# Expert weights of a mixture stage: gate and up laid out by partition, loaded in one transfer of 16 KB runs

## The chip, the cores and the metric

The kernel runs on one core of a Trainium2 chip. The metric is device time in microseconds (us) of one execution. TensorE (PE) multiplies matrices, VectorE (DVE), ScalarE (ACT) and GpSimd (POOL) work on tiles, and SyncE (SP) issues most of the transfers. Each core has 16 DMA engines, which serve the transfers of all issuing engines.

## The reference, cut to what matters

One layer of an encoder for 1024 new frames and 64 frames of a second stream (1088 tokens, width 1024). After attention and a layer norm each token goes to two of 32 experts:

```
t = h.reshape(-1, shp[-1])
...
hid = jax.nn.silu(jnp.einsum('td,edf->tef', t, w_g)) * jnp.einsum('td,edf->tef', t, w_u)
y = jnp.einsum('tef,efd->td', hid * gate[..., None], w_d)
```

`gate` is zero for all but two experts of a token. `w_g` and `w_u` are (32, 1024, 256) in float32, `w_d` is (32, 256, 1024). Each expert thus has 1 MB of gate, 1 MB of up and 1 MB of down weights.

## The kernel before

Five stages follow one another: input projection (to about 330 us), attention, output projection with routing (to about 820 us), the experts (to about 1175 us), and the final layer norm. The engines run separate programs, written by hand and ordered by semaphores; nothing reorders them.

**Routing** writes a list of token numbers and gate values per expert into `list_d` in DRAM. The expert stage works on 128 rows per expert, and rows without a token are skipped. It runs over 32 experts, in two groups of 16 (`TABS`). The list is read back into the tile `tab` in quarters of four experts (`PART`), the first group's four quarters all at once ahead of the stage, the second group's quarters one by one within it.

**One expert** passes through the engines as follows. GpSimd gathers its rows from `h_d` into `hg` (L2004; four buffers). TensorE turns them (L744), ScalarE copies them to `hgT`, VectorE computes the rest `hgTl`. ScalarE rounds the weights `wgu` to `whi` in four parts (L1148 through the helper `copy`; `round_gu`), VectorE makes the rest `wlo` (L1812). TensorE does 24 matmuls for gate and up (L1092), ScalarE the silu (L1417), VectorE the product `hid` (L1819), TensorE turns it and multiplies with `wdn` (L1112). ScalarE and VectorE scale half of the result each into `y` (L1148 and L1832; two buffers), and GpSimd scatters `y` to `pair_d` in DRAM (L2011).

**ScalarE's order** in a step is: silu of expert s-2, copy of the rows of s-1, half of the rounding of s, `y` of s-3, the other half. `y` waits until the scatter of two experts before has landed (`y_s`). **GpSimd's order** is: gather s, which waits for the list quarter (`tab_s`), then scatter s-6. **SP's order** (`refill`, `load_lists`) is, in the first group and in the second alike: load gate and up of expert s once the gate/up matmuls of expert s-4 have freed the slot (four slots), then load the down weights of expert s-2. In the second group, before every fourth `refill`, it loads one quarter of the list (L695). SP's transfers go through one hardware queue (q1) in order; the gathers and scatters go through GpSimd's (q0). Experts 0 and 1 are loaded during attention, 2 and 3 during the end of routing, 4 to 31 within the stage.

The gate and up weights lie in DRAM as in the reference, so a partition's tile (8 blocks of 512 values) is filled in runs of 256 values:

```
def load_gu(s, e):
    for c, name in ((0, "w_exp_gate"), (FE, "w_exp_up")):
        sp.dma_start(wgu[s][:, :, c:c + FE], a[name][0, bass.ds(e, 1)].rearrange(
            "a (k p) f -> p (a k) f", p=P)).then_inc(gu_s[s], 16)
```

Of the kernel before, what the change touches and what calls it, by code (L numbers as in the profile page):

```python
# [29 lines left out]
P = 128  # L30
D = 1024
KD = D // P
# [20 lines left out]
NE = NG * EPG  # L53
FE = 256
NEG = -3.0e38
SLOTS = 4
# [149 lines left out]
def need(eng, sem, value):  # L206

    if not isinstance(value, int) or value > 0:
        eng.wait_ge(sem, value)


def build(nc, a, out):
    with ExitStack() as ctx:  # L213
# [3 lines left out]
        def sem(name):  # L217
            return ctx.enter_context(nc.semaphore(name))
# [19 lines left out]
        wgu, wdn = [None] * SLOTS, [None] * SLOTS  # L238
# [178 lines left out]
        gu_s = [sem(f"gu_s{s}") for s in range(SLOTS)]  # L417
# [19 lines left out]
        def used(g, s, ring, per):  # L437

            return (g * (TABS // ring) + s // ring + 1) * per
# [24 lines left out]
        def _(sp):  # L464
# [51 lines left out]
                             qT[:, :, 0:R]).then_inc(late_s, 16)  # L516

            def load_gu(s, e):
                for c, name in ((0, "w_exp_gate"), (FE, "w_exp_up")):
                    sp.dma_start(wgu[s][:, :, c:c + FE], a[name][0, bass.ds(e, 1)].rearrange(  # L520
                        "a (k p) f -> p (a k) f", p=P)).then_inc(gu_s[s], 16)

            def load_dn(s, e):
                sp.dma_start(wdn[s][:], a["w_exp_down"][0, bass.ds(e, 1)].rearrange(
# [2 lines left out]
            def load_expert(e):  # L527
                load_gu(e, e)
                load_dn(e, e)
# [14 lines left out]
            for c, (c0, n) in enumerate(ZC):  # L544
                sp.dma_start(w_inr[:, :, c0:c0 + n], w3[:, :, c0:c0 + n]).then_inc(win_s[c], 16)
                if c in (0, 3):
                    k = (0, 3).index(c)
# [150 lines left out]
            def refill(g, s):  # L698

                e = g * TABS + s  # L700
                sp.wait_ge(S["gu_made"], e - SLOTS + 1)
                load_gu(s % SLOTS, (g % GROUPS) * TABS + s)
                if isinstance(g, int) and s < SLOTS + 2:
                    return
                sp.wait_ge(S["dn_made"], e - 2 - SLOTS + 1)
                load_dn((s - 2) % SLOTS, (g % GROUPS) * TABS + s - 2 if s >= 2 else ((g + 1) % GROUPS) * TABS + TABS + s - 2)
# [439 lines left out]
        def _(act):  # L1146
            def copy(dst, src, scale=None):
                return nc.scalar.activation(dst, src, ACT.Copy, scale=1.0 if scale is None else scale)  # L1148
# [254 lines left out]
            def round_gu(g, s, parts):  # L1403

                e, w = g * TABS + s, s % SLOTS
                if 0 in parts:
                    act.wait_ge(gu_s[w], used(g, s, SLOTS, 32))
                    need(act, S["gu_made"], e - 1)
                for c in parts:
                    k = slice(c * KD // GU_PARTS, (c + 1) * KD // GU_PARTS)  # L1410
                    copy(whi[s % 2][:, k, :].bitcast(F32R), wgu[w][:, k, :]).then_inc(S["whi_made"], 1)
# [14 lines left out]
            def body4(g, first, steps=range(TABS)):  # L1426
                for s in steps:
                    if during(s, TURN + 1, first):
                        silu(g, s - TURN - 1)
                    if during(s, TURN, first):  # L1430
                        rows_copy(g, s - TURN)
                    if during(s, 0, first):
                        round_gu(g, s, (0, 1))
                    if during(s, TURN + 2, first):
                        y_copy(g, s - TURN - 2)
                    if during(s, 0, first):
                        round_gu(g, s, (2, 3))
# [622 lines left out]
def rope_table():  # L2060
# [3 lines left out]
    for r in (ROPE, ROT):  # L2064
# [3 lines left out]
    return np.concatenate(cols, 1).astype(np.float32)  # L2068


_OUTS = [("y_prompt", (1, SEQ, D)), ("y_sample", (1, DEC, D)),
         ("new_ckv_p", (1, 1, SEQ, KVR)), ("new_kpe_p", (1, 1, SEQ, ROPE)),
         ("new_dk_p", (1, 1, SEQ, HD, 2 * DD)), ("new_dv_p", (1, 1, SEQ, HD, VD)),
# [25 lines left out]
```

## Time and profile before

| | |
|---|---|
| median of 3 runs | 1235.47 us (1232.34 to 1237.25) |
| the profiled execution | 1229.9 us |
| its span, first to last instruction | 1228.1 us |
| mean granted TensorE clock | 0.947 of 2.4 GHz |
| TensorE busy | 1082.7 us (88%) |
| VectorE, ScalarE busy | 652.2 us (53%), 479.9 us (39%) |
| gate and up loads | 64 of 1024 KB each, landing after 10.7 and 14.3 us (median) |
| down loads | 32 of 1024 KB each, landing after 13.5 us |
| moved by DMA | 203.60 MB, 162942 packets, 132464 of them from 512 B up to 2 KB |

Times in the views are in us from the span's start. A DMA share of 1 means that all 16 engines had a packet in work; it can read somewhat above 1. The time of an issue is what SP spent on it, not when the data landed. The wait behind an instruction names what came last by the profile, and can name the wrong one where several things are waited for.

### The profile page before, as it was taken

The page shows a single profiled execution, that of the slowest core. Times are in us where ns is not written, and L with a number is a line of the kernel's source. Part 1 is how long each engine was busy: PE and PEld are TensorE (multiplying, and loading weights), DVE is VectorE, ACT ScalarE, POOL GpSimd, SP SyncE. Part 2 cuts the span into 40 slices and gives each one's busy share as a digit, 9 for nine tenths or more (in the row PEclk, how much of TensorE's full clock was granted, in tenths as well). Part 3 has the DMA queues.
Part 4 walks back from the last instruction along what each step waited for, and adds up shares of the span by engine and source line. Part 5 has one row for each costly group of instructions (what it writes and reads, how often), then busy time and mean ns, then how long its engine had stood idle before and what let it go on. Part 6 is the DMA issues. An engine that isn't in the chain of part 4 may idle for free. (4 is left out here: it accounts for less than half of the span.)

```text
span 1228.1 us, 17483 instructions
## 1 busy us (share of the span) xinstructions
PE 1082.7 (88%) x6089; PEld 804.7 (66%) x6089; DVE 652.2 (53%) x1261; ACT 479.9 (39%) x997; POOL 275.1 (22%) x362
## 2 busy tenths in 40 slices
PE   5699999999859999988889999918999998999945
PEld 4588888888636666666667787716777766666622
DVE  2522222222125554566665788765777676676537
ACT  2412222222214444466663332115555464565412
POOL 0100000000003552233342333231222113213113
PEclk9899999999979999999999989957999999999977
DMA  9712222222557321052202211156999999999565
GB/s 266 231 40 74 80 88 87 87 88 79 136 121 254 83 72 50 27 167 64 64 1 75 86 56 66 65 195 204 342 364 366 356 330 341 335 334 316 198 245 199
DMA packets 162942, 203.60 MB, mean 166 GB/s; under 512 B 31472, under 2 KB 132464, under 8 KB 162864
## 3 DMA queue, kind: packets, MB, share of 16 engines
q1 hardware_dynamic: 153072, 184.70, 46.4%
q0 software_dynamic: 9792, 17.88, 4.0%
q8 instruction: 46, 0.75, 0.3%
q14 instruction: 32, 0.26, 0.1%
HBM read 172.25 MB, written 46.02 MB: 178 GB/s over the span
## 5 line engine op out<-in xcount | busy, mean ns | idle before, releaser
L1812 DVE TENSOR_TENSOR wlo<-wgu,whi 128x1024 fp32r<-128x1024 f32 x128 | 150.6, 1219 | 2.4 <-ACT whi L1148 2.0
L1602 DVE TENSOR_REDUCE nmax<-ps 128x1 f32<-128x1024 f32 (+5 forms) x144 | 98.1, 722 | 99.3 <-PE ps L911 91.5
L774 PE MATMUL ps<-w_in_sb,xT 128*128 128x512 f32 (+2 forms) x360 | 133.9, 372 | 9.8 <-DVE w_in_rest L1531 9.8
L774 PE MATMUL ps<-w_in_sb,xTl 128*128 128x512 f32 (+2 forms) x360 | 128.7, 358 | 0.0
L1148 ACT ACTIVATE whi<-wgu 128x1024 fp32r<-128x1024 f32 x128 | 127.9, 1056 | 0.0
L774 PE MATMUL ps<-w_in_rest,xT 128*128 128x512 f32 (+2 forms) x360 | 127.8, 355 | 0.0
L895 PE MATMUL ps<-hk,hq 64*128 64x512 f32 (+4 forms) x416 | 88.1, 525 | 40.0 <-ACT pr L1276 27.1
L1112 PE MATMUL ps<-wdn,hidT 128*128 128x512 f32 x256 | 115.5, 594 | 7.8 <-DVE hidT L1825 7.8
L1276 ACT ACTIVATE pr<-ps,nmax 128x1024 f32<-128x1024 f32 (+5 forms) x144 | 101.7, 712 | 30.7 <-DVE nmax L1602 29.8
L1092 PE MATMUL ps<-whi,hgT 128*128 128x512 f32 x256 | 104.6, 409 | 5.2 <-DVE hgTl L1803 5.2
L1955 POOL TENSOR_TENSOR rsum<-psums,const 128x2 f32<-128x2 f32 (+1 forms) x72 | 56.6, 786 | 227.5 <-ACT pr L1276 227.5
L1092 PE MATMUL ps<-wlo,hgT 128*128 128x512 f32 x256 | 102.1, 399 | 0.0
L1092 PE MATMUL ps<-whi,hgTl 128*128 128x512 f32 x256 | 101.4, 396 | 0.0
L1148 ACT ACTIVATE pT<-ps 128x512 f32<-128x512 f32 (+1 forms) x80 | 36.1, 462 | 121.2 <-PE ps L744 121.1
L774 PEld LDWEIGHTS ps<-w_in_sb,xT 128*128 128x128 f32 x360 | 69.0, 192 | 21.2 <-DVE w_in_rest L1531 10.5
L1112 PEld LDWEIGHTS ps<-wdn,hidT 128*128 128x128 f32 x256 | 46.2, 190 | 54.9 <-issue 53.5
L895 PEld LDWEIGHTS ps<-hk,hq 64*128 64x128 f32 (+1 forms) x416 | 35.1, 186 | 67.1 <-issue 39.6
L774 PEld LDWEIGHTS ps<-w_in_rest,xT 128*128 128x128 f32 x360 | 69.0, 192 | 11.6 <-issue 2.2
L774 PEld LDWEIGHTS ps<-w_in_sb,xTl 128*128 128x128 f32 x360 | 68.9, 191 | 9.4
L744 PE MATMUL ps<-const,pr 128*128 128x128 f32 (+2 forms) x468 | 69.1, 281 | 2.8 <-DVE pr L1615 1.6
L2004 POOL DMA_INDIRECT hg<-h_d,tab x32 | 36.0, 1124 | 151.8 <-PE ps L744 78.5
L1899 POOL TENSOR_SCALAR ms<-ss 128x2 f32<-128x2 f32 (+1 forms) x9 | 5.0, 560 | 288.1 <-ACT junk L1163 288.1
(198 smaller groups left out, 2085.5 us busy)
## 6 DMA issues: line engine op xcount, KB each, us to landing
wgu<-in_w_exp_gate SPq DMA_DIRECT2D x32, 1024.0 KB, 10.7
wgu<-in_w_exp_up SPq DMA_DIRECT2D x32, 1024.0 KB, 14.3
wdn<-in_w_exp_down SPq DMA_DIRECT2D x32, 1024.0 KB, 13.5
yy<-pair_d SPq DMA_DIRECT2D x8, 1024.0 KB, 12.4
w_in_raw<-in_w_in SPq DMA_DIRECT2D x3, 2048.0 KB, 10.7
x_in<-in_x_prompt SPq DMA_DIRECT2D x8, 512.0 KB, 3.5
w_raw<-in_w_out SPq DMA_DIRECT2D x1, 4096.0 KB, 13.1
xr<-in_x_prompt SPq DMA_DIRECT2D x8, 512.0 KB, 3.6
```

What stands on the lines that cost most here:

```text
L744: return pe.transpose(ps[0:n, bank, col:col + R], src, const[0:R, C_ID:C_ID + R])
L774: mm = pe.matmul(ps[:, bank, 0:n], x[p][:, k, :].bitcast(F32R), w[:, k, c0:c0 + n].bitcast(F32R), start=k == 0 and i == 0, stop=k == KD - ...
L895: mm = pe.matmul(ps[0:R, a.bank(m, c), 0:k1 - k0], hq[a.hp][half, q], hk[a.hp][half, k0:k1], start=True, stop=a.diff and (a.last or c < a. ...
L1092: mm = pe.matmul(ps[:, p, :], x[:, k, :].bitcast(F32R), wt[:, k, :].bitcast(F32R), start=k == 0 and n == 0, stop=k == KD - 1 and n == 2)
L1112: mm = pe.matmul(ps[:, 5 + half, :], hidT[p][:, k, :], wdn[w][:, k, 512 * half:512 * (half + 1)], start=k == 0, stop=k == 1)
L1148: return nc.scalar.activation(dst, src, ACT.Copy, scale=1.0 if scale is None else scale)
L1276: nc.scalar.activation(pr[a.p][m][0:R, 0:a.keys], sc, ACT.Exp, bias=nmax[a.p][0:R, m:m + 1], accum_out=psums[a.p6][0:R, m:m + 1]).then_inc ...
L1602: v.tensor_reduce(nmax[a.p][0:R, m:m + 1], sc, AX.X, ALU.max, negate=True).then_inc(S["max_done"], 1)
L1812: v.tensor_tensor(wlo[w][:, k, :].bitcast(F32R), wgu[w][:, k, :], whi[s % 2][:, k, :], ALU.subtract).then_inc(S["wlo_made"], 1)
L1899: ch(g.tensor_scalar(tmp, src, inv, eps, ALU.mult, ALU.add))
L1955: ch(g.tensor_tensor(r[0:R, 0:2], s[0:R, :], const[0:R, C_INV:C_INV + 2], ALU.pow))
L2004: g.indirect_dma_start(hg[s % AHEAD][:], None, h_d, bass.IndirectOffsetOnAxis(ap=tab[:, s, 0:1], axis=0), bounds_check=TOK - 1, oob_is_err ...
```

## The change

On the host the gate and up weights of an expert are put side by side and transposed to (expert, partition, 4096 values), in the order in which the tile holds them. The two loads with 1024 runs of 1 KB each become one load with 128 runs of 16 KB. Tile, slots and the rounding stay; the semaphore counts one load instead of two.

```diff
             def load_gu(s, e):
-                for c, name in ((0, "w_exp_gate"), (FE, "w_exp_up")):
-                    sp.dma_start(wgu[s][:, :, c:c + FE], a[name][0, bass.ds(e, 1)].rearrange(
-                        "a (k p) f -> p (a k) f", p=P)).then_inc(gu_s[s], 16)
+                sp.dma_start(wgu[s][:].rearrange("p k f -> p (k f)"), a["w_gu"][bass.ds(e, 1)].rearrange(
+                    "a p f -> p (a f)")).then_inc(gu_s[s], 16)
...
                 if 0 in parts:
-                    act.wait_ge(gu_s[w], used(g, s, SLOTS, 32))
+                    act.wait_ge(gu_s[w], used(g, s, SLOTS, 16))
                     need(act, S["gu_made"], e - 1)
...
+def gate_up_rows(gate, up):
+
+    w = np.concatenate([np.asarray(gate)[0], np.asarray(up)[0]], axis=2)
+    return w.reshape(NE, KD, P, 2 * FE).transpose(0, 2, 1, 3).reshape(NE, P, KD * 2 * FE)
+
+
...
+    given["w_gu"] = gate_up_rows(given.pop("w_exp_gate"), given.pop("w_exp_up"))
```

SP's program changes throughout the expert stage; one place is the passage from the first group to the second, around the first list quarter. `wgu` and `wdn` are the weight slots, `tab` is the list, `more` holds the number of passes. Before, SP's rows there are:

```order
L520 DMA wgu_203<-in_w_exp_gate 128x8x256 [waits gu_made]
L520 DMA wgu_203<-in_w_exp_up 128x8x256
L524 DMA wdn_55<-in_w_exp_down 128x2x1024 [waits dn_made]
L713 TENSOR_LOAD more [waits swp_done]
L713 ISA x2
L714 UNCONDITIONAL_BRANCH
L714 ISA
L695 ISA [waits y_s0,y_s1]
L695 ISA
L695 DMA tab<-list_d 128x16
```

And with the change:

```order
L519 DMA wgu_203<-in_w_gu 128x4096 [waits gu_made]
L523 DMA wdn_55<-in_w_exp_down 128x2x1024 [waits dn_made]
L712 TENSOR_LOAD more [waits swp_done]
L712 ISA x2
L713 UNCONDITIONAL_BRANCH
L713 ISA
L694 ISA [waits y_s0,y_s1]
L694 ISA
L694 DMA tab<-list_d 128x16
```

One DMA is gone ahead of the list; the order of the rest and the waits are the same, and line numbers are one lower.

## Rows read from the trace of the kernel before

**Rows 1.** Busy us by stretch: PE, PEld, DVE, ACT, POOL, PEclk, DMA share, GB/s.

```profile
860.00:980.00 120.00, 120.00 (x503) 83.90 (x502) 84.83 (x94) 69.04 (x94) 28.09 (x23) 1.00 1.02 357
980.00:1140.00 160.00, 151.69 (x627) 104.79 (x627) 108.33 (x121) 88.58 (x122) 36.76 (x30) 1.00 0.98 330
```

**Rows 2.** ScalarE's timeline, expert stage: start, us, instruction, idle before and releaser.

```profile
863.39 0.38 ACT L1417 ACTIVATE sil<-ps 128x256 f32<-128x256 f32 x1 [3.12 <-PE ps L1092]
...
973.86 0.38 ACT L1417 ACTIVATE sil<-ps 128x256 f32<-128x256 f32 x1 [3.08 <-PE ps L1092]
...
984.17 0.69 ACT L1148 ACTIVATE y<-ps,tab 128x512 f32<-128x512 f32 x1 [6.84 <-DMA pair_d<-y,tab]
...
986.65 0.37 ACT L1417 ACTIVATE sil<-ps 128x256 f32<-128x256 f32 x1
...
995.60 0.38 ACT L1417 ACTIVATE sil<-ps 128x256 f32<-128x256 f32 x1 [3.23 <-PE ps L1092]
...
1165.06 0.39 ACT L1417 ACTIVATE sil<-ps 128x256 f32<-128x256 f32 x1 [4.93 <-PE ps L1092]
```

**Rows 3.** ScalarE's waits, 835 to 1180: us in total, times, longest.

```profile
ACT y L1148 <- DMA pair_d<-y,tab: 31.4, 4, 9.0
```

**Rows 4.** GpSimd's timeline, 950 to 1020.

```profile
950.73 1.17 POOL L2011 DMA_INDIRECT pair_d<-y,tab  x1 [4.25 <-issue]
974.75 1.01 POOL L2004 DMA_INDIRECT hg<-h_d,tab  x1 [22.85 <-PE ps L744]
976.07 1.02 POOL L2011 DMA_INDIRECT pair_d<-y,tab  x1 [0.30 <-issue]
...
1018.15 1.02 POOL L2004 DMA_INDIRECT hg<-h_d,tab  x1 [23.21 <-DMA tab<-list_d]
```

**Rows 5.** SP's waits for a free slot: 843 to 945, then 945 to 1135.

```profile
SPq L520 <- PE ps L1092: 59.2, 10, 16.8
...
SPq L520 <- PE ps L1092: 0.3, 1, 0.3
```

**Rows 6.** SP's timeline at 375 and at 955: start, us of the issue.

```profile
375.54 0.59 SPq L638 DMA_DIRECT2D w_raw<-in_w_out  x1
376.17 0.58 SPq L520 DMA_DIRECT2D wgu<-in_w_exp_gate  x1
...
955.85 1.41 SPq L520 DMA_DIRECT2D wgu<-in_w_exp_gate  x1
957.29 3.50 SPq L520 DMA_DIRECT2D wgu<-in_w_exp_up  x1
960.83 4.01 SPq L524 DMA_DIRECT2D wdn<-in_w_exp_down  x1
966.46 0.37 SPq L695 DMA_DIRECT2D tab<-list_d  x1
```

**Rows 7.** Stretches of one kind of transfer, and one without; columns as above.

```profile
382.00:384.00 2.00, 2.00 (x24) 1.25 (x22) 0.72 (x1) 0.30 (x1) 0.00 (x0) 1.00 1.02 418
...
388.00:390.00 2.00, 2.00 (x22) 1.28 (x18) 1.07 (x4) 1.47 (x6) 1.32 (x2) 1.00 1.11 357
390.00:392.00 2.00, 2.00 (x18) 1.08 (x14) 0.50 (x3) 0.00 (x0) 1.92 (x3) 1.00 1.08 347
...
816.00:818.00 2.00, 0.64 (x2) 0.50 (x2) 1.13 (x7) 0.00 (x0) 0.97 (x1) 0.50 0.03 2
```

**Rows 8.** DMA traffic, 860 to 1140: total, then issues, count, median us to landing.

```profile
DMA packets 69292, 95.66 MB, mean 342 GB/s; under 512 B 5917, under 2 KB 59346, under 8 KB 69273
...
pair_d<-y,tab POOLq DMA_INDIRECT x27, 8.1
```

**Rows 9.** The gathers' landing times over the whole stage, from the tile `hg`.

```profile
DMA to landing us min/median/max: 4.2/7.8/9.7
```

## The prediction

> **What bounds the kernel now.** I read the busy time by stretch first, because one engine's share of the whole span mixes stages. The change touches only the loads of the expert stage, which runs from about 835 to 1175 us. There TensorE is busy for all of 120.00 us between 860 and 980 and for 151.69 of 160 us between 980 and 1140, while the DMA share is 1.02 and 0.98 [rows 1]. So both TensorE and the DMA engines are full in the first stretch, and in the second TensorE loses time although the DMA engines are still full.
>
> ScalarE's timeline says how much TensorE loses. The silu of an expert follows its last gate/up matmul directly, so the distance between two silus is one expert's step. Expert 2's silu starts at 863.39 and expert 13's at 973.86: eleven steps in 110.47 us, 10.04 each [rows 2]. That is TensorE's own pace. From expert 2 to expert 31 (1165.06) there are 29 steps. At that pace they would take 291.2 us; they take 301.7. **The stage loses 10.4 us**, all of it after 973.86.
>
> It is lost in four places of one kind. ScalarE waits for the scatter of rows (`pair_d`) before it may overwrite `y`: four waits, 31.4 us in all, the longest 9.0 [rows 3]. In the first one `y` starts at 984.17 after 6.84 us, and it pushes back ScalarE's rounding of the next expert's weights and the silu after that [rows 2]. The two steps from 973.86 to 995.60 take 21.74 instead of 20.08, so 6.84 us of ScalarE's wait cost TensorE 1.7; the other 5.2 are covered by work that stood ahead. For all four: 31.4 less 10.4 leaves 21.0, again 5.2 each. The longest wait then costs 9.0 - 5.2 = 3.8.
>
> The scatter is late because GpSimd works in order. A gather stands before it, and that gather needs the list of its four experts (`tab`). GpSimd ends a scatter shortly after 950.73 and next works at 974.75; the delayed scatter goes out at 976.07, and the same pause stands before 1018.15, there put down to `tab` by name [rows 4]. (The view names TensorE at 974.75; but the rows it turns were done long before, and the list had been issued 8.3 us earlier.) The list is late because SP issues it, in order, behind the weights, and SP is held by a full queue. Until 945 SP waited 59.2 us in ten waits for TensorE to free a slot; from 945 to 1135 it waited 0.3 us once [rows 5]. Just before the list the gate, up and down issues took 1.41, 3.50 and 4.01 us, and the list went out at 966.46 [rows 6]. An issue without a queue in front took 0.58 us at 376.17 [rows 6].
>
> **The change, part by part.**
>
> *Transfer time.* Gate and up weights are 2.10 MB per expert. Where they flow alone as 1 KB runs, at 388 to 392 us, the rate is 357 and 347 GB/s at a DMA share of 1.11 and 1.08 [rows 7]; I know that they flow there from the issue order, 4 MB of `w_raw` at 375.54 and then the gate load [rows 6]. At 352 that is 5.96 us. No row shows 16 KB runs. The ends: no gain from longer runs (5.96 us), or the rate of the nearest rows, 4 KB runs of `w_raw` at 382 to 384, 418 GB/s [rows 7], which gives 5.02 us. A loss is not excluded either, and is a rival below. I take 418, since 4 KB is the nearest length and the step from 1 to 4 KB goes upward. That saves 0.94 us of DMA time per expert.
>
> *Whether the DMA engines then keep up.* Between 860 and 1140 they moved 95.66 MB for 27 experts [rows 8], 3.54 MB each. At the first stretch's 357 GB/s that is 9.92 us, at the second's 330 it is 10.7, beside TensorE's 10.04. Less 0.94 it is 9.0 to 9.8: below TensorE's step at both ends. The queue in front of SP then no longer grows.
>
> *The list.* SP may load expert 15's weights once expert 11's gate/up is done, at about 973.86 - 2 x 10.04 = 953.8. With short issues the list follows within some 3 us, before 957 in place of 966.46. In front of it in the queue lie one expert's gate, up and down weights, 3.15 MB or 7.5 us at 418 GB/s, and some 0.4 MB of gathered and scattered rows, about 1 us. It lands around 965, against 974.75 now: 9 to 10 us earlier. The worst of the four places needs 3.8 us, so all four disappear with a reserve of about 5 us.
>
> *Row moves between the long runs.* Gathers and scatters share the DMA engines. A load has 128 runs, 8 for each of 16 engines; 16 KB at 418/16 GB/s takes 0.63 us, so one load can stand in front of a row move for at most 5.0 us. Gathers land in 4.2 us at best and 7.8 in the middle [rows 9], scatters in 8.1 [rows 8]. A scatter has from one `y` to the next of the same buffer, two steps: the delayed one, sent near 966, would be wanted at 984.17 - 6.84 = 977.3, or 982.5 with the 5.2 us of cover. 966 + 8.1 + 5.0 = 979. I cost this at nothing, covered by those steps; without the cover it would be up to 5 us in each of four places, 20 us.
>
> *At nothing.* SP issues 32 DMAs fewer and SP ends no chain of this stage once it is on time. ScalarE's wait counts to 16 instead of 32 and the same weights arrive. The loads of experts 2 and 3 end earlier, but by 816 the DMA share is 0.03 already [rows 7] and TensorE is then waiting for routing. The end after 1175 loads `yy`, which is not touched. TensorE's granted clock is 1.00 in the stretch and stays there.
>
> **Sum.** 1229.9 us of the profiled execution (span 1228.1 and 1.8 around it) less 10.4 gives 1219.5. The profiled execution lies 5.6 below the median of the runs, 1235.5; taken from that, the forecast is **1225 us**.
>
> **Rivals.**
>
> *No change: it is not the run length that limits.* Then the rate stays near 352 GB/s, the queue stays full, the list lands at 974.75 and the time stays at 1235. Speaking for it: the DMA share in the stage is already at 1. Against: 418 GB/s for 4 KB runs on the same core [rows 7]. A weaker form is likelier, where the list comes only some us earlier because it still lies behind 3.15 MB, and half of the 10.4 us remains: 1230. The Trainium skill ("DMA: Bandwidth & Descriptors", Where 436 GB/s comes from) says that for transfers between HBM and SBUF the HBM side, about 358 GB/s per core, binds. By that rule gate and up would still need 5.9 us and the time would stay at 1235; the 418 GB/s row speaks against it here.
>
> *Slower, by turns on the DMA engines.* Place: gathers and scatters beside a gate/up load. If each row waits for a whole 16 KB run, row moves land up to 5.0 us later; if the list doesn't come earlier at the same time, each of the four waits loses its full 5.0: 4 x 5.0 = +20, 1255 us. It decides from the point at which the row moves are later by more than the list is earlier. For it: gathers already take 7.8 us against 4.2 at best. Against: only 8 runs per engine and step. The Trainium skill ("DMA: Bandwidth & Descriptors", Queues, rings and completion order) says that an engine takes turns between queues packet by packet, which points this way.
>
> *Slower, by the long transfers themselves.* If 16 KB to one partition moves below 352 GB/s, the stage becomes DMA-bound: 28 loads, at 300 GB/s 1.03 us more each, +29, 1264 us. Nothing in the trace points to it but that no such run is there.
>
> **How the numbers follow.** The forecast, all or nearly all of the 10.4 us, has 0.64. No change has 0.08, the weak form 0.14, row moves 0.08, slower long transfers 0.06. A measurement of this kernel can tell about 0.5%, 6 us, from no change; the forecast is 0.8%. Faster by more than that: 0.66, from the forecast and a little of the weak form; within: 0.21; slower: 0.13. The range starts at 1218, since the unprofiled runs may lose more in the same four places than the profiled one did (they are up to 7 us longer), and reaches to 1240, the whole of no change; the slower cases are left out.
>
> **What would show it.** Right: SP again waits for TensorE throughout the stage, and issues in it take well under 1 us; the list goes out about 3 us after its turn; the four waits of `y` for `pair_d` are gone; TensorE is busy in all of 980 to 1140; the steps are 10.04 us from expert 2 to 31; the DMA share falls to some 0.9. Wrong: a DMA share still at 1 with lower GB/s (the long transfers themselves), or gathers and scatters landing in 13 us with the waits of `y` still there (turns), or lists early and the waits unchanged (then my chain is wrong).

## The result and the profile after

The changed kernel takes **1224.64 us** (median of 7 runs, 1220.77 to 1226.51), the kernel before 1232.34 on the same chip (7 runs, 1230.76 to 1237.25): ratio 0.993, 95% interval 0.9912 to 0.9948, so 6 to 11 us faster. The profiled execution of the changed kernel took 1224.64 us, span 1222.8, granted clock 0.942.

First the stage in two stretches (columns as in [rows 1]):

```profile
860.00:980.00 120.00, 120.00 (x504) 83.88 (x502) 85.82 (x97) 70.88 (x96) 29.20 (x24) 1.00 0.96 367
980.00:1140.00 160.00, 158.67 (x668) 111.38 (x667) 113.63 (x127) 92.95 (x127) 37.22 (x29) 1.00 0.91 347
```

Against [rows 1], TensorE's idle time between 980 and 1140 fell from 8.3 to 1.3 us, and the DMA share from 1.02 and 0.98 to 0.96 and 0.91, while more was moved: 367 and 347 GB/s against 357 and 330.

SP's waits from 843 to 1135 (us in total, times, longest), and its timeline at the first list quarter, which answer to [rows 5] and [rows 6]:

```profile
SPq L519 <- PE ps L1091: 256.4, 28, 16.2
```

```profile
955.69 0.33 SPq L519 DMA_DIRECT2D wgu<-in_w_gu  x1
956.06 0.43 SPq L523 DMA_DIRECT2D wdn<-in_w_exp_down  x1
958.12 0.35 SPq L694 DMA_DIRECT2D tab<-list_d  x1
```

SP now waits for TensorE in every step, and the issues at this place are not held up: 0.33 and 0.43 us in place of 1.41, 3.50 and 4.01. (The longest issue of weights in the whole execution took 1.7 us, where it was 8.4.) The list goes out 2.4 us after the weights of its step.

GpSimd's timeline, 950 to 975, answers to [rows 4]:

```profile
952.62 1.17 POOL L2010 DMA_INDIRECT pair_d<-y,tab  x1 [4.24 <-issue]
971.20 1.02 POOL L2003 DMA_INDIRECT hg<-h_d,tab  x1 [17.41 <-ACT y L1147]
```

The pause before the gather is 17.41 us instead of 22.85. (The view names ScalarE there; the list landed 12.1 us after its issue, at 970.2, 1.0 us ahead of the gather.) Counted from the silu of expert 13 (973.86 before, 975.75 now) the gather comes 4.55 us ahead of it; before it came 0.89 us behind it. The list thus landed 5.4 us earlier against the work of the stage, although it went out 10.2 us earlier on that count (966.46 - 973.86 = -7.40 before, 958.12 - 975.75 = -17.63 now).

ScalarE's timeline (as [rows 2]), and the line of its waits that answers to [rows 3]:

```profile
865.28 0.38 ACT L1416 ACTIVATE sil<-ps 128x256 f32<-128x256 f32 x1 [3.14 <-PE ps L1091]
...
1015.94 0.38 ACT L1416 ACTIVATE sil<-ps 128x256 f32<-128x256 f32 x1 [3.08 <-PE ps L1091]
...
1026.46 0.69 ACT L1147 ACTIVATE y<-ps,tab 128x512 f32<-128x512 f32 x1 [7.12 <-DMA pair_d<-y,tab]
...
1037.91 0.38 ACT L1416 ACTIVATE sil<-ps 128x256 f32<-128x256 f32 x1 [3.27 <-PE ps L1091]
...
1158.49 0.38 ACT L1416 ACTIVATE sil<-ps 128x256 f32<-128x256 f32 x1 [4.94 <-PE ps L1091]
```

```profile
ACT y L1147 <- DMA pair_d<-y,tab: 12.7, 4, 7.1
```

The 29 steps from expert 2 to 31 take 293.2 us: **the stage loses 2.0 us where it lost 10.4**. Four waits for the scatter are still there, 12.7 us in place of 31.4. Three are 1.07 to 2.40 us and cost next to nothing. The one of 7.12 us stretches its two steps to 21.97 us against 20.08: it costs the 1.9 that are left, which is 7.1 less the 5.2 us of cover. It stands where the wait of 9.0 stood before, at the second quarter of the list.

Last the DMA traffic from 860 to 1140, beside [rows 8] (total, then landing times):

```profile
DMA packets 19779, 99.49 MB, mean 355 GB/s; under 512 B 5659, under 2 KB 5659, under 8 KB 16387
...
wgu<-in_w_gu SPq DMA_DIRECT2D x26, 2048.0 KB, 11.5
wdn<-in_w_exp_down SPq DMA_DIRECT2D x28, 1024.0 KB, 15.3
pair_d<-y,tab POOLq DMA_INDIRECT x28, 11.0
hg<-h_d,tab POOLq DMA_INDIRECT x25, 11.5
tab<-list_d SPq DMA_DIRECT2D x4, 8.0 KB, 12.0
```

The scatters land after 11.0 us where it was 8.1, the gathers after 11.5 where it was 8.0: row moves have become slower beside the long runs. The list lands after 12.0. The 11.0 has a weakness: with runs of 8 and 16 KB and the lists as before, the trace has a landing for every second scatter only, those of one of the two `y` buffers. For that same half, between 930 and 1125 us, the medians are 7.8 us before and 13.6 with the change.

Outside the loop the profile of the changed kernel is slower: the silu of expert 2 comes 1.9 us later than in [rows 2], and the time from the last silu to the end is 64.3 instead of 63.0 (63.0 to 63.8 in the seven experiments). Over the nine kernels profiled in this study, none of which touches the work ahead of the stage but in the run length of four experts' weights, the first of these lies between 863.0 and 871.0, and the two extremes are both kernels whose loop ran nearly without loss. So the later start doesn't go with the loop; it reads as scatter of the executions, but no kernel here was profiled twice to show it. The 1.3 us at the end go with TensorE's clock: from 20 to 30 us after the last silu the granted clock was 0.55, where it was 0.69 before, and TensorE did 10 matmuls in 7.06 us of work there instead of 13 in 6.79. Start and end together are why the two profiles differ by 5.3 us and not by 8.5.

### The profile page after: what moved, and what is told of

Same layout as the page of the kernel before. It is cut to its first block and busy times, and to the rows that moved or that the text cites. A ratio compares the mean times of both kernels' runs of the same rounds, so it can differ in the third digit from the quotient of the medians.

```text
span 1222.8 us, 17449 instructions
## 1 busy us (share of the span) xinstructions
PE 1085.0 (89%) x6089; PEld 807.5 (66%) x6089; DVE 652.7 (53%) x1261; ACT 480.6 (39%) x997; POOL 275.3 (23%) x362
## 5 line engine op out<-in xcount | busy, mean ns | idle before, releaser
L773 PEld LDWEIGHTS ps<-w_in_rest,xT 128*128 128x128 f32 x360 | 69.1, 192 | 11.7 <-issue 2.2
L2010 POOL DMA_INDIRECT pair_d<-y,tab x32 | 43.2, 1349 | 125.9 <-DVE y L1831 110.5
## 6 DMA issues: line engine op xcount, KB each, us to landing
wgu<-in_w_gu SPq DMA_DIRECT2D x32, 2048.0 KB, 11.5
```

What stands on the lines that cost most here:

```text
L773: mm = pe.matmul(ps[:, bank, 0:n], x[p][:, k, :].bitcast(F32R), w[:, k, c0:c0 + n].bitcast(F32R), start=k == 0 and i == 0, stop=k == KD - ...
L2010: g.indirect_dma_start(pair_d, bass.IndirectOffsetOnAxis(ap=tab[:, s % TABS, 1:2], axis=0), y[s % 2][:], None, bounds_check=2 * TOK - 1, o ...
```

## The experiments

Two theories stood at first for what the change does. Theory 1 is the prediction's: shorter transfer time empties the queue, the list comes earlier, and the stage's whole loss hangs on the list. Theory 2: the loss is the DMA engines' own throughput with 1 KB runs, and the late list is only where it shows first. A third question was whether the slower row moves are the price of 16 KB runs.

In each, "loss" is the time from the silu of expert 2 to that of expert 31 less 291.2 us, from the profiled execution.

**The kernel before, lists early.** The four list quarters of the second group are loaded two experts earlier; the weights stay in 1 KB runs. (`list_d` gets rows for one more pass, which the last early load reads.)

```diff
+            def next_list(g):
+                for p in range(2):
+                    sp.wait_ge(y_s[p], ((g - 1) * TABS + PART) // 2 * 16)
+                settle(sp)
+                sp.dma_start(tab[:, 0:PART, :], list_d[...]).then_inc(tab_s[0], 16)
...
                 for s in range(TABS):
-                    if s % PART == 0:
-                        load_lists(s // PART, g)
+                    if s == TABS - LEAD:
+                        next_list(g + 1)
+                    elif (s + LEAD) % PART == 0:
+                        load_lists((s + LEAD) // PART, g)
                     refill(g, s)
```

> The kernel before, with nothing changed in the weights; only the four list quarters of the second group are loaded two experts earlier. Theory 1 (the loss of 10.4 us hangs on the list that lands late): the waits of y for pair_d go from 31.4 us to near 0, TensorE is busy in all of 980 to 1140, and the time falls by 8 to 10 us to about 1223. Rival (the DMA engines are simply full, the list is only where it shows): the lists land early, but the waits move to the weights (whi waiting for wgu) or stay at y, and the time falls by less than 3 us.

Measured: 1229.51 us (12 runs) against 1231.75 (20 runs), ratio 0.9973 (0.9952 to 0.9994). Loss 5.75 us. ScalarE waits no longer for `pair_d`, but for weights; its longest waits for data from 835 to 1180:

```profile
ACT whi L1160 <- DMA wgu<-in_w_exp_up: 39.6, 13, 8.5
```

And the stage's second stretch:

```profile
980.00:1140.00 160.00, 156.34 (x648) 108.56 (x647) 109.08 (x122) 89.98 (x123) 37.70 (x29) 0.99 0.99 334
```

An early list alone brings under half of the loss, and 2.2 us of time (0.7 to 5.9), where theory 1 expected 8 to 10. Behind it the second limit shows: with 1 KB runs the weights themselves arrive late, at a DMA share of 0.99 and 334 GB/s. Of the 5.75 us, nearly all is lost at one place, behind the wait of 8.5; the other twelve are covered. Theory 1 is half right, and so is theory 2.

**The changed kernel, lists early.** The same edit on the 16 KB version.

> The changed kernel with the four list quarters two experts earlier. Theory 1: the 12.7 us of waits of y for pair_d, of which one of 7.1 costs about 1.9 us, go to 0; the time falls by 2 us to about 1222.5, and the steps are 10.04 us from the third expert to the last. Rival: no difference. With the first kernel of this call it also shows what the long runs are worth once the list is out of the way: theory 1 says nothing beyond noise (under 2 us), the rival says that the long runs stay ahead by 5 us or more.

Measured: 1223.61 us (7 runs), ratio to before 0.9913 (0.9883 to 0.9944). Loss 0.14 us; no wait for `pair_d` and none for weights among ScalarE's:

```profile
980.00:1140.00 160.00, 160.00 (x671) 111.83 (x670) 115.56 (x128) 95.05 (x128) 39.19 (x30) 1.00 0.93 355
```

TensorE is busy in all of the stretch. What the change left of the loss goes once the list is early; by time the two 16 KB versions can't be told apart (0.993 and 0.9913 with overlapping intervals). Against the 1 KB version with early lists the long runs stay ahead by 5.9 us (1229.51 and 1223.61), as the rival said and theory 1 did not. With run length and early list together the loop runs at TensorE's pace.

**Runs of 4 KB**, one load as in the change. The host puts two of the eight blocks of 512 values side by side for each partition:

```diff
-                sp.dma_start(wgu[s][:].rearrange("p k f -> p (k f)"), a["w_gu"][bass.ds(e, 1)].rearrange(
-                    "a p f -> p (a f)")).then_inc(gu_s[s], 16)
+                sp.dma_start(wgu[s][:].rearrange("p (j k) f -> p j (k f)", j=4), a["w_gu"][bass.ds(e, 1)].rearrange(
+                    "a j p f -> p (a j) f")).then_inc(gu_s[s], 16)
...
-    return w.reshape(NE, KD, P, 2 * FE).transpose(0, 2, 1, 3).reshape(NE, P, KD * 2 * FE)
+    return w.reshape(NE, 4, KD // 4, P, 2 * FE).transpose(0, 1, 3, 2, 4).reshape(NE, 4, P, KD // 4 * 2 * FE)
```

> The changed kernel with the weights laid out so that one load has 512 runs of 4 KB. Theory 2 (row moves take turns with weight runs, and long runs make them late): gathers land after 8 to 9 us instead of 10.9, scatters after 8 to 9 instead of 11.0, the lists after 8 to 10 instead of 12 to 15, the waits of y shrink under 5.2 us each, the time is 0 to 2 us below the changed kernel. Rival (a longer run moves faster and nothing else counts): row moves land as with 16 KB, the DMA share rises, the time is 1 to 4 us above the changed kernel.

Measured: 1223.54 us (8 runs), ratio 0.9938 (0.9915 to 0.9962). Loss 1.1 us. DMA issues from 860 to 1140:

```profile
wgu<-in_w_gu SPq DMA_DIRECT2D x26, 2048.0 KB, 14.9
...
pair_d<-y,tab POOLq DMA_INDIRECT x28, 8.4
hg<-h_d,tab POOLq DMA_INDIRECT x25, 9.0
tab<-list_d SPq DMA_DIRECT2D x4, 8.0 KB, 14.8
```

Scatters and gathers land again nearly as before (8.1 and 8.0), so the 16 KB runs did slow them. But the weights and the list, in SP's queue, land later than with 16 KB: the list after 14.8 us, not the 8 to 10 expected. So the waits of `y` did not shrink as expected: there are five, 21.9 us in all, the longest 6.2. What the row moves gain, SP's queue loses. The time is the same.

**Runs of 4 KB, lists early.** Both edits.

> 4 KB runs and early lists together. Theory 1: no wait of y for pair_d is left and the time equals that of 16 KB runs with early lists, about 1222.5, since TensorE's own pace of 10.04 us per expert is then all there is. Rival: the run length still shows, by 2 us or more.

Measured: 1220.57 us (6 runs), ratio 0.9914 (0.9884 to 0.9943). Loss 0.14 us. ScalarE's waits:

```profile
ACT whi L1159 <- DMA wgu<-in_w_gu: 19.4, 9, 4.4
```

Nine waits for weights, the longest 4.4 us, all covered. By time it can't be told from the 16 KB version with early lists; both stand at the end of what the loop can give, and both are the best versions of this study.

**One load, but 1 KB runs.** Until here the change had two parts: long runs, and one load in place of two. This keeps the one load and undoes the runs, with the 4 KB version's edit at sixteen pieces of 256 values:

```diff
+                sp.dma_start(wgu[s][:].rearrange("p k (c f) -> p (k c) f", c=2), a["w_gu"][bass.ds(e, 1)].rearrange(
+                    "a j p f -> p (a j) f")).then_inc(gu_s[s], 16)
```

> The changed kernel with one load per expert, as there, but in 1 KB runs as before: on the host each expert lies as (16 blocks, 128 partitions, 256 values). Undoes the run length alone; the single load, its single wait and SP's shorter list of instructions stay. If the run length is the cause: as before, gate and up alone at about 350 GB/s, DMA share 1.0 or more from 860 to 1140, waits of y for pair_d of about 30 us in all (or weights arriving late in their place), a stage loss of 8 to 11 us, 1232 us. If it is the number of loads and issues: as with the change, SP waiting for TensorE some 250 us in the stage, stage loss about 2 us, 1224 us.

Measured: 1231.94 us (12 runs) against 1232.49 (22 runs), ratio 0.9984 (0.9968 to 0.9999). Loss 9.3 us. The second stretch, then SP's timeline around the list:

```profile
980.00:1140.00 160.00, 152.79 (x631) 105.66 (x631) 108.43 (x121) 87.89 (x121) 40.88 (x31) 1.00 0.98 335
```

```profile
957.62 0.67 SPq L519 DMA_DIRECT2D wgu<-in_w_gu  x1
958.34 8.31 SPq L523 DMA_DIRECT2D wdn<-in_w_exp_down  x1
968.26 0.37 SPq L694 DMA_DIRECT2D tab<-list_d  x1
```

All as before: the down load's issue is held for 8.31 us and the list goes out 10 us after its turn. Dropping a load is worth about 1 us of loss, or 2 us (0.1 to 3.9) of time. The rest is the run length. That has two sides that no run here separates: longer runs move faster, and a load has fewer of them, so whether the queue in front of SP is full by bytes or by the number of runs stays open.

**Runs of 2 KB**, the 4 KB edit with eight pieces in place of four.

> The changed kernel with 1024 runs of 2 KB in one load. By run length: 352 GB/s with 1 KB and 418 with 4 KB are 46.5 and 156.8 ns per run and engine, which on a straight line is 9.7 ns per run and 0.0359 ns per byte; 2 KB then takes 83 ns, 393 GB/s, 5.34 us per expert, 0.6 less than with 1 KB runs. Need per expert then about 9.9 to 10 us by the time the 4 KB version gives (share 0.97), so right at TensorE's step of 10.04: stage loss between 1 and 5 us, 1226 us, gathers landing in about 8 us. If a threshold between 1 and 2 KB counts instead of a cost per run: rate 418 or more, stage loss at most 1.5 us, 1223 us. If only one load instead of two counts: no difference from the run of 1 KB in one load.

Measured: 1227.44 us (11 runs), ratio 0.9948 (0.9931 to 0.9966). Loss 5.7 us. Gate and up alone, and the stage:

```profile
388.00:390.00 2.00, 2.00 (x15) 0.87 (x12) 0.50 (x3) 0.00 (x0) 1.92 (x3) 1.00 1.05 385
390.00:392.00 2.00, 1.88 (x27) 1.43 (x26) 1.86 (x4) 1.66 (x6) 1.22 (x1) 1.00 1.06 398
...
980.00:1140.00 160.00, 155.90 (x648) 108.43 (x647) 112.02 (x126) 90.53 (x123) 37.13 (x30) 1.00 0.97 346
```

The two rates lie around the 393 GB/s of the straight line between 1 and 4 KB (a fixed time per run and one per byte), and stay short of the 418 that a threshold between 1 and 2 KB would have given. The loss came out a little above the 1 to 5 us expected: SP's down issue is still held for 4.6 us at the list's turn, as a step's 3.54 MB at 346 GB/s and a share of 0.97 need 9.9 us, right at TensorE's 10.04.

**Runs of 8 KB**, the same edit with two pieces.

> The changed kernel with 256 runs of 8 KB in one load. If row moves wait for whole runs: landing of gathers and scatters between those with 4 KB (9.0 and 8.4) and 16 KB (10.9 and 11.0), about 9.7 and 9.5 us; the list between 14.8 and 12 us. Rate alone about 430 GB/s, DMA share 0.95, stage loss 1 to 2 us, 1224 us. If landing doesn't go by run length but by queue depth: gathers as with 16 KB or as with 4 KB, without a step between.

Measured: 1222.06 us (6 runs), ratio 0.991 (0.9882 to 0.9937). Loss 0.67 us. Landing times from 860 to 1140:

```profile
pair_d<-y,tab POOLq DMA_INDIRECT x28, 9.7
hg<-h_d,tab POOLq DMA_INDIRECT x25, 10.3
tab<-list_d SPq DMA_DIRECT2D x4, 8.0 KB, 14.0
```

A step between 4 and 16 KB, as the turns want it. It holds for the gathers, which all have a landing, and for the half of the scatters that has one with every run length (8.7 us with 4 KB, 10.5 with 8, 13.6 with 16, counted as above). All of it together, with a star where only that half is counted:

| runs | loads | lists | loss, us | scatter / gather landing | ratio to before |
|---|---|---|---|---|---|
| 1 KB (before) | 2 | as before | 10.4 | 8.1 / 8.0 | 1 |
| 1 KB | 1 | as before | 9.3 | 8.0 / 8.2 | 0.9984 (0.9968 to 0.9999) |
| 1 KB | 2 | early | 5.75 | 7.8 / 7.4 | 0.9973 (0.9952 to 0.9994) |
| 2 KB | 1 | as before | 5.7 | 7.8 / 8.2 | 0.9948 (0.9931 to 0.9966) |
| 4 KB | 1 | as before | 1.1 | 8.4 / 9.0 | 0.9938 (0.9915 to 0.9962) |
| 8 KB | 1 | as before | 0.67 | 9.7* / 10.3 | 0.991 (0.9882 to 0.9937) |
| 16 KB (the change) | 1 | as before | 2.0 | 11.0* / 11.5 | 0.993 (0.9912 to 0.9948) |
| 16 KB | 1 | early | 0.14 | 8.9 / 10.4 | 0.9913 (0.9883 to 0.9944) |
| 4 KB | 1 | early | 0.14 | 8.3 / 7.8 | 0.9914 (0.9884 to 0.9943) |

The fall of the loss against 10.4, taken from 1232 us, lies in the interval of each ratio. Each loss comes from one profiled execution; from 4 KB up they differ by less than the ratios can tell apart.

## Why the prediction came out as it did

*What bounds.* Right. The loss sat in ScalarE's waits for the scatter, and those on the list: with early lists the waits for `pair_d` were gone in both versions.

*Cover of 5.2 us.* Right, and seen again: a wait of 7.12 us cost 1.9, waits up to 2.40 cost next to nothing, and with 4 KB runs the longest, 6.2, cost 1.0 while three of 4.9 cost under 0.1 each.

*Transfer time.* Right in direction and a little low in size. Gate and up alone were taken at 418 GB/s. The changed kernel's stretches of gate and up with little beside them, one at the place of [rows 7] and one at the start of the stage:

```profile
388.00:392.00 4.00, 4.00 (x37) 2.44 (x36) 2.00 (x4) 1.33 (x6) 3.87 (x4) 1.00 1.00 420
...
850.00:852.00 2.00, 2.00 (x10) 1.63 (x9) 2.00 (x4) 1.84 (x2) 0.00 (x0) 1.00 1.01 434
```

The Trainium skill ("DMA: Bandwidth & Descriptors", Where 436 GB/s comes from) has the HBM side bind transfers between HBM and SBUF at about 358 GB/s, and gives 435 for the fabric's ports. On this one core the rows lie above the first figure and within the second: 420 and 434 GB/s from DRAM with 16 KB runs, and 347 to 357 only with 1 KB runs.

*Whether the DMA engines keep up.* Right: 367 GB/s at a share of 0.96 is 382 at full share, 9.27 us for 3.54 MB, within the 9.0 to 9.8. What the prediction did not see is that this was a second limit in its own right: with the list early and 1 KB runs, 5.75 us stayed lost to late weights. The loss of before was not the list's alone.

*The list.* **This is the step that failed.** The list was to be issued before 957 and to land around 965, 9 to 10 us earlier, so that "all four disappear with a reserve of about 5 us". It was issued early, as said (958.12 in a stage that runs 1.9 us later), but landed at 970.2, 12.1 us later, not 8; against the stage it came 5.4 us earlier. (The 974.75 of the prediction is the start of the gather; the list itself had landed at 973.8.) DMA traffic from 958 to 971:

```profile
DMA packets 817, 4.85 MB, mean 373 GB/s; under 512 B 196, under 2 KB 196, under 8 KB 630
...
tab<-list_d SPq DMA_DIRECT2D x1, 8.0 KB, 12.1
```

In the list's 12.1 us some 4.5 MB were moved, not 3.5, and at 373 GB/s, not 418. The queue in front was not one expert's 3.15 MB: the down weights of the step before, issued at 946.02, land 16.5 us after their issue, at 962.5, so part of them still stood in front. A queue in which SP is no longer held up is not an empty one; the step left out what lay ahead of the last three loads, and took the rate of one kind of transfer alone for the mixture. Of the reserve of about 5 us some 1.6 was left (5.4 less the 3.8 that the worst place needed), too little for the slower scatter that follows.

*Row moves between the long runs.* Put at nothing, with a bound of 5.0 us. The bound did not hold for all of them: from 860 to 1140 the slowest gather landed after 19.7 us where it was 9.7, the slowest scatter after 14.7 where it was 9.2. What stood in front of these, beyond the one load that the bound allowed for, isn't shown. "At nothing" leaned on the early list. At the place of the longest wait the views show the silu ahead, the scatter and the `y` that waits for it before, then the scatter with the change (its silu and `y`, at 1015.94 and 1026.46, stand above):

```profile
1015.67 0.38 ACT L1417 ACTIVATE sil<-ps 128x256 f32<-128x256 f32 x1 [3.08 <-PE ps L1092]
1019.47 1.02 POOL L2011 DMA_INDIRECT pair_d<-y,tab  x1 [0.30 <-issue]
1028.10 0.69 ACT L1148 ACTIVATE y<-ps,tab 128x512 f32<-128x512 f32 x1 [9.01 <-DMA pair_d<-y,tab]
```

```profile
1014.36 1.02 POOL L2010 DMA_INDIRECT pair_d<-y,tab  x1 [0.30 <-issue]
```

Counted from the silu, the scatter goes out 5.4 us earlier (3.80 behind it before, 1.58 ahead of it now), but `y` can start only 12.1 us after it instead of 8.6. So the wait fell from 9.0 to 7.1 us. With the scatter as fast as before it would have been 3.6, and with a list 9 to 10 us earlier, as predicted, about 3; the 5.2 us of cover hide either. The 1.9 us that stayed take both misses.

The runs of 4, 8 and 16 KB show that run length slows the row moves: 9.0, 10.3 and 11.5 us for gathers. It is not run length alone: with 16 KB runs and early lists, where no bunch of gathers and scatters follows a late list, scatters land after 8.9 us and gathers after 10.4. The Trainium skill ("DMA: Bandwidth & Descriptors", Queues, rings and completion order) has each engine take turns between queues packet by packet; the landing times agree, as they grow with the length of a run.

*At nothing.* One load in place of two was put there. With 1 KB runs it was worth 1.1 us of loss and 0.1 to 3.9 us of time, a small part of the whole.

*The sum.* 8.5 us of the 10.4 came back in the loop. The forecast of 1225, taken from the median of 1235.5, met the 1224.6 in part by luck, since two things offset each other: the kernel before ran at 1232.3 in the comparison, 3 us below the median that the forecast started from, and the gain was 7.7 us and not 10.4.

*The rivals.* No change is refuted by the rates and by the shares. The weak form named the right mechanism (the list still behind the weights), at a lower price: 2.0 us stayed, not half of 10.4. Turns on the DMA engines exist, but their place in the time is 1.9 us in one wait, not 20. Slower long transfers: the opposite was measured.

## What to carry to other kernels

Where DMA engines are full beside a busy TensorE, look at the length of the runs before the order of the loads: here 1 to 4 KB took nearly all there was, and neither one load for two nor an early list alone did. When you work out when a small load lands, count all that is still in its queue, the loads of the step before too, at the rate of the mixed stretch. And a longer run is not better for everybody: with 16 KB in place of 4 KB the gathers landed later (11.5 us for 9.0), the list and the weights earlier (12.0 for 14.8, 11.5 for 14.9), and the time was the same. Look at both before you choose, and issue a small load that others wait for well ahead.

## What the runs showed that was not expected

A 16 KB run goes as one packet. The page's counts of the whole execution, before and after:

```profile
DMA packets 162942, 203.60 MB, mean 166 GB/s; under 512 B 31472, under 2 KB 132464, under 8 KB 162864
```

```profile
DMA packets 100990, 203.60 MB, mean 167 GB/s; under 512 B 30960, under 2 KB 66416, under 8 KB 96816
```

The difference of 61952 is the 65536 runs of 1 KB less 4096 of 16 KB, which is 61440, and 512 packets below 512 B: 16 for each of the 32 loads that are gone.

With longer runs the list lands later after its issue, 8.1 us with 1 KB runs (one or two loads), 11.7 with 2 KB and 12.0 to 14.8 from 4 KB up. That fits an SP which is held up less and so has more bytes in the queue ahead of the list. Landing after the issue is then no measure of when the data is there: the gather that needs the first quarter came 4.55 us ahead of the silu of expert 13 with 16 KB and 0.2 us ahead with 1 KB in one load.
